# Another order of the projection chunks and of the attention sub-blocks in the second half of each pass

**Profile.** How to read it: one execution, slowest core, us unless ns; L and a number is a source line. 1 busy time by engine, 2 the same in 40 slices (tenths; PEclk the granted TensorE clock), 3 DMA queues, 4 the chain that set the end, 5 groups by cost and what they waited for, 6 DMA issues and landing times.

```text
span 2681.4 us, 57456 instructions; the slowest of 8 cores (2674.4 to 2681.4 us)
## 1 busy us (share of the span) xinstructions
PE 2556.7 (95%) x19028; PEld 1493.7 (56%) x19028; DVE 1752.9 (65%) x4904; ACT 1063.0 (40%) x2339; POOL 383.6 (14%) x718
## 2 busy tenths in 40 slices
PE   5999999999999999999999999999999989999994
PEld 3666656555565555555555444465555555555552
DVE  2566631877658777577765877767765787677645
ACT  1444410544325444154441544244441534344444
POOL 2111111111111111111111111111111221111110
PEclk8999999999999999999999999999999999999997
DMA  9666577767676666766667877876667989966673
GB/s 167 120 116 112 90 125 124 127 121 126 103 125 110 107 102 102 127 113 105 105 103 126 132 127 124 138 123 106 105 104 117 160 146 159 159 107 109 104 134 116
DMA packets 116158, 323.49 MB, mean 121 GB/s; under 512 B 12576, under 2 KB 42016, under 8 KB 115744
## 3 DMA queue, kind: packets, MB, share of 16 engines
q0 software_dynamic: 105888, 299.35, 68.4%
q1 hardware_dynamic: 9984, 20.47, 2.4%
HBM read 610.69 MB, written 8.39 MB: 231 GB/s over the span
## 4 chain that ended last, share of the span: by engine, by line
PE 83%; DVE 8%; issue 4%; DMA 2%; ACT 1%; DVEq 0%; POOL 0%; ACTq 0%; POOLq 0%
PE psum L499 53%; PE psum L532 19%; PE psum L601 2%; PE psum L586 2%; PE psum L575 2%; PE psum L545 2%; DMA arena<-mask 2%; DVE arena L841 1%; PE psum L509 1%; PE psum L560 1%; DVE arena L872 1%; DVE arena L892 0%; DVE arena L884 0%; DMA arena<-wO 0%; DVE arena L975 0%
## 5 line engine op out<-in xcount | busy, mean ns | idle before, releaser
L499 PE MATMUL psum<-arena 128*128 128x512 bf16 (+2 forms) x11120 | 1699.1, 310 | 50.1 <-DVE arena L997 18.4
L499 PEld LDWEIGHTS psum<-arena 128*128 128x128 bf16 x11120 | 908.4, 98 | 742.6 <-issue 76.9
L532 PE MATMUL psum<-arena 128*128 128x512 bf16 (+3 forms) x3584 | 534.0, 310 | 7.8 <-DVE arena L892 4.9
L872 DVE CUSTOM_DVE_ANT_0 arena<-psum,arena 128x256 f32<-128x256 f32 x608 | 270.3, 481 | 308.5 <-PE psum L575 307.1
L532 PEld LDWEIGHTS psum<-arena 128*128 128x128 bf16 x3584 | 295.3, 98 | 238.1 <-issue 12.0
L761 ACT ACTIVATE arena<-arena 128x257 f32<-128x257 f32 x608 | 303.3, 502 | 134.0 <-DVE arena L872 130.5
L1090 POOL DMA_DIRECT2D arena<-wA x272 | 144.9, 534 | 1125.7 <-PE psum L499 930.3
L1075 DVE SCALAR_TENSOR_TENSOR arena<-psum,arena 128x640 f32<-128x640 f32 (+3 forms) x128 | 101.0, 789 | 200.2 <-PE psum L532 200.1
L884 DVE TENSOR_SCALAR arena<-arena 128x256 bf16<-128x256 f32 x608 | 187.9, 351 | 62.9 <-DVE arena L879 53.6
L714 ACT ACTIVATE arena<-arena 128x640 f32<-128x640 f32 (+3 forms) x128 | 112.8, 892 | 289.4 <-DVE arena L987 289.4
L685 ACT ACTIVATE arena<-psum,arena 128x640 f32<-128x640 f32 (+3 forms) x128 | 98.2, 767 | 277.7 <-PE psum L499 277.6
(11 more groups left out here) (85 smaller groups left out, 1985.8 us busy)
## 6 DMA issues: line engine op xcount, KB each, us to landing
arena<-wA POOLq DMA_DIRECT2D x272, 512.0 KB, 6.1
arena<-wG POOLq DMA_DIRECT2D x128, 512.0 KB, 5.4
arena<-wO POOLq DMA_DIRECT2D x128, 512.0 KB, 5.6
arena<-wE POOLq DMA_DIRECT2D x128, 64.0 KB, 5.8
arena<-xT SPq DMA_DIRECT2D x4, 1536.0 KB, 11.5
arena<-xT SPq DMA_DIRECT2D x4, 1280.0 KB, 9.0
outT<-arena SPq DMA_DIRECT2D x16, 320.0 KB, 2.2
arena<-wP POOLq DMA_DIRECT2D x32, 128.0 KB, 5.6
```

The source lines that it names most:

```text
L499: mm = pe.matmul(out[:, c:d], lhsT=W[:, dc, :], rhs=xh(p, dc, a + c, a + d), start=(dc == 0), stop=(dc == DC - 1))
L532: mm = pe.matmul(out[:, a:b], lhsT=W[:, c, :], rhs=ab(p, c)[:, a:b], start=(k == 0), stop=(k == DC - 1))
L872: dve.tensor_tensor_reduce(out=SC[:, k, hd, 0:256], in0=score_bank[:, hd * 256:hd * 256 + 256], in1=pair[:, hd, :], scale=-0.125, scalar=S ...
```

**Timings so far.**

| what | value |
|---|---|
| median of 3 runs | 2682.49 us (2681.8 to 2682.58) |
| the profiled execution's own time | 2682.97 us |
| its span, slowest core (core 3) | 2681.4 us (8 cores: 2674.4 to 2681.4) |
| TensorE busy | 2556.7 us, 95% |
| VectorE busy | 1752.9 us, 65% |
| ScalarE busy | 1063.0 us, 40% |
| chain that ended last | TensorE 83%, VectorE 8%, issue 4%, DMA 2% |

**Reference program.**

```python
def hybrid_layer(x, p_i, ...):                     # x (2, 4096, 2048), 4 layers
    h = jnp.einsum('bsd,dc->bsc', x, w_in) + b_in
    q, k, v, g_attn, u_pool, g_pool = jnp.split(h, SPLIT_POINTS, axis=-1)
    a = banded_sink_attention(q, k, v, sinks, bias_hqk, valid) * jax.nn.silu(g_attn)  # 16 heads of 64, window 128
    b = multiscale_pool(u_pool, w_pool, pool_scale) * jax.nn.silu(g_pool)             # windows 2, 4, 8, 16
    mix = jnp.einsum('bsc,cd->bsd', jnp.concatenate([a, b], axis=-1), w_out)
    ple = jax.nn.sigmoid(jnp.einsum('bsd,de->bse', x, w_gate_ple)) * jnp.einsum('bsp,pd->bsd', p_i, w_ple)
    return layer_norm(DEEPNORM_ALPHA * x + mix + ple, ln_gain, ln_bias)
```

**Change tried.** The list of slots is another one from slot 27 on, the pool maps hang on other chunks, and the sub-blocks are spread by other formulas.

```diff
--- before.py
+++ after.py
@@ -130,19 +130,18 @@
         self.edge = 128 * (4 - self.b0) if half == "A" else None
         self.subs = [(j, i) for j in range(8) for i in range(self.nb)]
         seq = [("k", 0), ("v", 0), ("q", 0)]
-        for j in range(8):
+        for j in range(4):
             a = "u" if j % 2 == 0 else "gp"
             ab = (j, j + 1) if j % 2 == 0 else (j - 1, j)
-            seq += [(a, ab[0]), ("ga", j), ("g", 2 * j), (a, ab[1])]
-            seq += [("q", j + 1)] if j < 7 else []
-            seq += [("g", 2 * j + 1)]
+            seq += [(a, ab[0]), ("ga", j), ("g", 2 * j), (a, ab[1]), ("q", j + 1), ("g", 2 * j + 1)]
+        seq += [("u", 4), ("ga", 4), ("g", 8), ("q", 5), ("u", 5), ("g", 9), ("ga", 5), ("gp", 4), ("q", 6), ("g", 10), ("gp", 5),
+                ("ga", 6), ("g", 11), ("q", 7), ("u", 6), ("g", 12), ("ga", 7), ("u", 7), ("g", 13), ("gp", 6), ("g", 14),
+                ("gp", 7), ("g", 15)]
         self.slots = [Slot(*k) for k in seq]
         last = len(seq) - 1
-        for s in self.slots:
-            if s.kind == "ga" and s.idx in (1, 3, 5):
-                s.map.append(s.idx - 1)
-            if s.kind == "q" and s.idx in (2, 4, 6):
-                s.map.append(s.idx - 1)
+        at_slot = {(s.kind, s.idx): n for n, s in enumerate(self.slots)}
+        for jb, with_chunk in enumerate([("ga", 1), ("q", 2), ("ga", 3), ("q", 4), ("q", 6), ("ga", 6)]):
+            self.slots[at_slot[with_chunk]].map.append(jb)
         self.slots[-1].map = [6, 7]
         for d in range(16):
             self.slots[2 + d].square.append(d)
@@ -152,13 +151,13 @@
             for i in range(4):
                 self.slots[25 + 4 * k + i].root += [(k, 4 * i + m) for m in range(4) if 4 * i + m < NROOT]
         self.late = []
-        lowest = [3 + max(6 * j - 1, 0) for j, _ in self.subs]
-        latest = [last - 1] * len(self.subs)
-        for n in reversed(range(len(self.subs) - 1)):
-            latest[n] = max(latest[n + 1] - 1, lowest[n])
         at = 2
-        for n, low in enumerate(lowest):
-            at = min(max(at + 1, low, 3 + n * 45 // (len(self.subs) - 1)), latest[n])
+        for n, (j, i) in enumerate(self.subs):
+            if self.nb > 5:
+                at = n + 3 - (n > 10) - (n > 33)
+            else:
+                at = max(at + 1, at_slot["q", j] + 1, 3 + n * 42 // (len(self.subs) - 1))
+            assert at > at_slot["q", j] and at + 3 > at_slot["ga", j]
             self.slots[at].score.append(n)
             self.slots[min(at + 2, last)].turn.append(n)
             (self.slots[at + 3].value if at + 3 <= last else self.late).append(n)
```

**Predicted.** TensorE was taken to bound the kernel, with only its few waits to win. Gains of 8.5, 1.5 and 2.5 us make 12.5 us, less 4 us of crowding: net 8.5 us, 2674 us, with 2667 to 2683 us in 8 of 10 cases.

**After the run.** The edit hardly moved the run time (-0.16%).

The kernel takes 2678.85 us (median) against 2682.64 us for the kernel before in the same series; the ratio is 0.9984, with a 95% interval of 0.9976 to 0.9992. That is 3.8 us less. The profiled execution took 2678.28 us. In the new kernel every line behind the change has a number lower by one: 498 is a projection chunk, 531 an output chunk, 559 a pool map, 574 scores, 585 transposes, 600 values, 891 the gating.

What follows compares the result with a forecast made beforehand.

Steps and rivals of the forecast that it cites:

- a gain of over 0.2%: Whole kernel: faster by over 0.2%, chance 0.62; within 0.2% had 0.28, slower by over 0.2% had 0.10.
- The ends of the passes: Last two sub-blocks of each five-block pass: 2.1 us of waits go, 0.4 us comes; 1.7 us times five, 8.5 us gained.
- the three waits of 0.9, 0.6 and 0.6 us: End of a five-block pass: transpose waits 0.9 us for ScalarE, value product 0.6 and first output chunk 0.6 for VectorE; all go.
- a new one of 0.4 us for the pool map: Five-block passes: the pool map behind the last embedding gate will wait some 0.4 us for ScalarE.
- The crowding in the passes of five blocks: Slots 26 to 45 filled without a gap: VectorE's 73% rises towards 80%, 0.6 us more waiting per pass, 4 us in all.
- The passes of four and three blocks: Ends of these passes: the waits there go too, some 1.5 us gained.
- The first pass: Near its end two sub-blocks no longer share a slot, where waits are 5.9 us; late values remain; 2.5 us gained.
- the sharing only moves: First pass: the sharing of a slot by two sub-blocks only moves to other slots; 2.5 us of gain counted.

**Why the prediction was right in direction and too large.**

The measured 2678.85 us lies in the forecast range of 2667 to 2683 us and the kernel became faster as forecast, but by 3.8 us and not by 8.5 us. That is 0.16% by the ratio (0.08 to 0.24%), or 4.3 us, while a gain of over 0.2% had been held likeliest. The small difference is a gain larger than forecast, less a loss where a gain was forecast: for the passes of five blocks the prediction had 8.5 - 4 = 4.5 us of gain and the traces show 13.0 us, for the other three passes it had 1.5 + 2.5 = 4 us of gain and they lost 9.5 us. That the sum still lay in the range is in part luck, because the two errors, of 8.5 and 13.5 us, go against each other.

**The main cause.** A pass is a list of 50 slots, each a projection chunk with the other work hung on it, and then 16 output chunks. The new order and places win 13.0 us in the five passes of five blocks, above all because their attention sub-blocks now end before the output chunks. In the passes of six, four and three blocks the same change gives 9.5 us back, most of it through its places for their sub-blocks (lengths of passes in the traces, mean of four cores). With the change in the passes of five blocks alone the kernel took 2670.43 us, and the other three passes together were at 934.9 us again, after 945.3 with the whole change and 935.8 before. With the new order of the chunks but all sub-blocks in their old slots these three took 938.5 us, so 6.8 of the 9.5 us come with the places and 2.7 us are there with the order alone.

**The ends of the passes: right mechanism, size too small.** The prediction took the three waits of 0.9, 0.6 and 0.6 us at the end of a pass of five blocks, less a new one of 0.4 us for the pool map, so 8.5 us in five passes. They went as described, and the new one measured 0.5 us. The whole gain was 13.0 us (12.9 us before the passes are rounded). Of it 9.9 us lie in the output chunks, 69.5 us instead of 71.5 in each pass but the last, of which 1.2 us were waits; the other 0.8 us is the two value products themselves, which moved into the slots, and the two breaks that they made in the run of output matmuls. The slots became 3.0 us shorter in all, although they took these products in; 2.6 us of that lie in slots 0 to 26, where the list of chunks is the old one and only the spacing of the sub-blocks is new, and the prediction had nothing for that. Of the 13.0 us, 11.0 are waits that the traces show in the one kernel and not in the other. That the places and not the order of the chunks bring most of this was shown by the new order with the sub-blocks left in their old slots: 2683.38 us, 1.0001 of the time before, output parts of 71.5 us again, and 2.1 of the 13.0 us left in the five passes. The earlier end and the other spacing were not tried apart.

**The crowding in the passes of five blocks: smaller than taken, and outweighed.** The prediction took 4 us off (0.6 us for each pass, which makes 3 us in five), because twenty sub-blocks stand in twenty slots in a row and VectorE has more to do there. VectorE's busy share in the second half of pass 3 went from 73% to 75% and not towards 80%, and TensorE's waits in slots 27 to 49 of the five passes fell from 9.0 to 5.0 us in all. Two effects are in this. With the new order and the old places the waits in slots 27 to 43 were 0.9 us instead of 4.6 us; with the new places they were 2.7 us. So the crowding did cost some 1.8 us, and the new order of the chunks, which the prediction gave no gain, took away 3.7 us.

**The passes of four and three blocks: sign wrong.** The prediction expected 1.5 us of gain from their ends. Their output parts did get 1.3 and 0.9 us shorter, but the slots before grew, so that the passes lost 2.5 and 1.5 us. In the pass of four blocks slots 0 to 26 went from 116.9 to 119.8 us and the waits in them from 1.6 to 4.0 us. The list of chunks is the same up to there, and with the sub-blocks in their old slots it was 116.9 us again: the other spacing is the cause. For four blocks the new formula puts the four sub-blocks of a pair in four slots in a row (20 to 23, then 26 to 29), where the old one left gaps; the added waits are mostly those of projection chunks for ScalarE's reading of an earlier chunk, 2.9 us in slots 10 to 26 after 0.7 us. In the pass of three blocks slots 27 to 49 went from 85.1 to 87.7 us, and were still 86.7 us with the old slots; there the order of the chunks costs most of it. Which of the waits comes first in these two passes was not tried.

**The first pass: the step that failed.** In the pass of six blocks two sub-blocks share a slot twice, at slots 3 and 44 before and at 13 and 35 after. The prediction counted the waits at the end of the pass, 5.9 us, as what the pair at slot 44 costs, said that the sharing only moves, and put 2.5 us of gain in the sum without a working. It had no price for the new places. And 1.5 of the 5.9 us are waits of the two late sub-blocks, 0.9 and 0.6 us, which stay in this pass. Mean of four cores: slots 3 to 9 became 4.3 us shorter and slots 44 to 49 7.4 us, while slots 10 to 26 grew by 7.2 us and slots 27 to 43 by 9.7 us. So the pass is 5.5 us longer, where 2.5 us less had been counted. The pair at the start had been the cheapest because other waits stood beside it: without it TensorE waits 2.9 us there for weights, after 5.5 us for the sub-blocks with it. With the two pairs back at slots 3 and 44 and all else as changed, the kernel took 2674.21 us, slots 10 to 43 had no wait again, and the pass was 3.5 us shorter than with the change; the other 2.0 us stayed, 1.5 of them in slots 44 to 49 with the waits of before and more time at the lower clock.

How a shared slot costs so much is seen at slot 35 of the changed kernel. TensorE on core 2 (start us, length, line; line 498 a chunk, 585 transposes, 600 values; in brackets the idle time before and who ended it):

```profile
275.23 5.36 PE L498 MATMUL psum<-arena 128*128 128x512 bf16 x31
...
283.21 0.38 PE L585 MATMUL psum<-arena 128*128 128x128 bf16 x4 [2.18 <-ACT arena L755]
...
283.68 7.04 PE L498 MATMUL psum<-arena 128*128 128x512 bf16 x31
...
295.04 0.59 PE L600 MATMUL psum<-arena 128*128 128x128 bf16 x4 [3.01 <-DVE arena L891]
295.43 8.12 PE L498 MATMUL psum<-arena 128*128 128x512 bf16 x31
```

VectorE in the same stretch (786 finishes an attention gate, 806 multiplies a pool map, 891 gates a sub-block):

```profile
292.81 0.96 DVE L786 SCALAR_TENSOR_TENSOR arena<-arena 128x768 f32<-128x768 f32 x1 [0.83 <-ACT arena L689]
293.68 1.01 DVE L806 SCALAR_TENSOR_TENSOR arena<-psum,arena 128x768 bf16<-128x768 f32 x1
294.61 0.28 DVE L891 SCALAR_TENSOR_TENSOR arena<-psum,arena 128x128 bf16<-128x128 f32 x1
```

The second transpose of the slot waits for ScalarE's copy of the first, and the second value product for the gating of the first. That gating comes in VectorE's program behind the slot's attention gate and the pool map that the change hung on the same slot, so the wait is 3.0 us, against 2.2 us for the pair at slot 44 before; the pair at slot 13, whose second value stands behind an attention gate without a map, waits 2.7 us. The chunks behind the waits take 7.0 and 8.1 us instead of 5.4, because the clock was down in these stretches (granted clock in the last column but two):

```profile
284.00:287.40 3.40, 3.40 (x13) 1.67 (x11) 1.15 (x5) 1.50 (x5) 0.00 (x0) 0.50 0.43 86
294.20:301.00 6.80, 5.96 (x22) 2.99 (x23) 1.75 (x7) 0.00 (x0) 0.00 (x0) 0.50 0.23 46
301.00:311.00 10.00, 9.89 (x70) 6.25 (x71) 4.54 (x16) 3.02 (x7) 1.30 (x3) 1.00 0.38 59
```

**What to carry to other kernels.**

A schedule that one formula sets for passes of several sizes has to be judged for each size: here five passes won 13 us and three lost 9.5 us, and the new schedule for the one size alone took 2670 us instead of 2679. An overfull slot has no fixed price; look at what its second member has to wait behind in each engine's own order, and put it where the engine waits for something else anyway.

**What the runs showed of the hardware.**

TensorE's granted clock fell from 1.00 to 0.50, from 2.4 to 1.2 GHz, behind single waits of 2.2 and 3.0 us in an otherwise busy stretch, and it did so on some cores only: behind the same wait of 2.2 us core 2 ran the next chunk in 7.04 us and core 1 in 5.36 us. In the first pass of the changed kernel, cores 0 to 3 had 6.8, 3.4, 13.6 and 3.4 us at the lower level after the start, that is after 100 us, all within or right behind the stretches of the two shared slots. In the kernel before the same cores had 3.4, 0, 0 and 3.4 us there, behind the shared slot 44. So one and the same program differs by some microseconds from core to core (2670.9 to 2676.7 us in the profiled execution), and the slowest of eight cores is measured.

The Trainium skill, on its page "TensorE: Matmul & The Clock Gate" in the section "What's actually happening", names two states of the clock, half and full, and says that activity lifts the half one. The trace agrees on the states: the granted clock of every stretch that it records in the first pass was 0.50 or 1.00.
